# Thirteen of sixteen memory units as three rounded products of split operands

**Trace summary.** One profiled execution on the slowest core, in us unless ns is written; L12 is line 12 of the kernel. 1 busy time (PEld: TensorE's weight loads), 2 busy tenths in 40 slices (PEclk: granted clock), 3 DMA queues, 4 the chain that ended last, 5 costly groups with the idle time before them and its releaser, 6 DMA issues.

```text
span 623.9 us, 10601 instructions; the slowest of 8 cores (621.4 to 623.9 us)
## 1 busy us (share of the span) xinstructions
PE 603.5 (97%) x4392; PEld 569.6 (91%) x4392; DVE 266.3 (43%) x733; ACT 127.8 (20%) x296; POOL 18.7 (3%) x44
## 2 busy tenths in 40 slices
PE   3999999999989999999999999999999999999995
PEld 2889999999978887899987889999999999999995
DVE  3242221759848889825564321111113722222003
ACT  4103311231423331110247320000012200001000
POOL 3000000000000000000000000000001000000000
PEclk9999999999999999999999999999999999999998
DMA  8996787347376000064694466688988778878821
GB/s 237 307 312 195 264 246 215 98 143 266 135 145 175 2 0 1 1 239 152 199 343 148 130 209 206 214 267 271 304 265 276 238 264 279 273 269 268 269 101 38
DMA packets 39184, 124.19 MB, mean 199 GB/s; under 512 B 9272, under 2 KB 9912, under 8 KB 38624
## 3 DMA queue, kind: packets, MB, share of 16 engines
q1 hardware_dynamic: 39136, 123.51, 62.8%
HBM read 121.21 MB, written 2.28 MB: 198 GB/s over the span
## 4 chain that ended last, share of the span: by engine, by line
PE 94%; DVE 3%; DMA 1%; ACT 1%; issue 1%; SPq 0%; DVEq 0%
PE PS L508 47%; PE PS L913 7%; PE PS L635 6%; PE PS L649 6%; PE PS L522 5%; PE PS L531 5%; PE PS L683 3%; PE PS L587 2%; PE PS L618 2%; PE PS L695 2%; PE PS L666 2%; DMA w_raw<-in_weights 1%; PE PS L820 1%; PE PS L844 1%; PE PS L808 1%
## 5 line engine op out<-in xcount | busy, mean ns | idle before, releaser
L508 PE MATMUL PS<-A_own,w_raw 128*128 128x144 f32 (+1 forms) x1152 | 155.6, 293 | 0.0
L508 PEld LDWEIGHTS PS<-A_own,w_raw 128*128 128x128 f32 x1152 | 150.4, 190 | 1.6 <-issue 1.5
L508 PE MATMUL PS<-f_op,w_raw 128*128 128x144 f32 x704 | 87.0, 286 | 0.0
L508 PEld LDWEIGHTS PS<-f_op,w_raw 128*128 128x128 f32 x704 | 86.5, 190 | 0.4 <-issue 0.2
L1477 DVE SCALAR_TENSOR_TENSOR c_out<-ext,taps,c_out 128x174 f32<-128x174 f32 x240 | 76.7, 393 | 0.0
L913 PE MATMUL PS<-G_op,w_raw 128*128 128x144 f32 x352 | 43.3, 286 | 0.0
L913 PEld LDWEIGHTS PS<-G_op,w_raw 128*128 128x128 f32 x352 | 43.2, 190 | 0.0
L1676 DVE SCALAR_TENSOR_TENSOR ga<-g_th,PS 128x144 f32<-128x144 f32 x24 | 7.3, 304 | 81.1 <-PE PS L508 81.1
L522 PE MATMUL PS<-A_mem,w_raw 128*128 128x256 f32 x128 | 31.5, 406 | 10.5 <-DMA w_raw<-in_weights 10.5
L522 PEld LDWEIGHTS PS<-A_mem,w_raw 128*128 128x128 f32 x128 | 25.7, 205 | 14.3 <-issue 10.5
L531 PE MATMUL PS<-w_raw,A_mem 128*128 128x128 f32 x256 | 29.7, 277 | 0.0
(11 more groups left out here) (265 smaller groups left out, 764.2 us busy)
## 6 DMA issues: line engine op xcount, KB each, us to landing
w_raw<-in_weights SPq DMA_DIRECT2D x202, 512.0 KB, 4.7
w_raw<-in_x_rows SPq DMA_DIRECT2D x8, 512.0 KB, 7.9
A_hist<-in_x_chunks SPq DMA_DIRECT2D x7, 512.0 KB, 5.3
x_in<-in_x_chunks SPq DMA_DIRECT2D x3, 512.0 KB, 6.8
C_S<-in_state_c SPq DMA_DIRECT2D x1, 1028.0 KB, 9.5
out_state_s<-C_S SPq DMA_DIRECT2D x1, 1028.0 KB, 7.0
cache_kT<-in_cache_k SPq DMA_DIRECT2D x1, 1024.0 KB, 12.7
cache_v<-in_cache_v SPq DMA_DIRECT2D x1, 1024.0 KB, 11.9
```

Of the source, the lines that this page charges most:

```text
L508: last = nc.tensor.matmul(out_tile(out_no(u), width), raw(u)[:, k], moving(k), start=k == 0, stop=k == KT - 1)
```

**Old kernel.**

| | us |
|---|---|
| time, median of 3 runs (625.67 to 626.25) | 626.23 |
| the profiled execution's own time | 625.73 |
| its span, slowest core | 623.9 |
| PE busy | 603.5 (97%) |
| PEld busy | 569.6 (91%) |
| DVE busy | 266.3 (43%) |
| ACT busy | 127.8 (20%) |
| wait of PE for the first weights | 10.5 |
| first unit of the convolution inputs begins | 72.73 |

**Task.**

```python
def mem_kv(mem, g, w):
    kv = rms_norm(mem, g) @ w              # (256, 1024) @ (1024, 2048), float32
    mk, mv = jnp.split(kv, 2, axis=-1)
    return mk.reshape(B, MEM_LEN, XA_HEADS, XA_DH), mv.reshape(B, MEM_LEN, XA_HEADS, XA_DH)
...
xn = rms_norm(x, g_mix_pre)
q, k, v, o, ig, fg, glu, xq, gates = jnp.split(xn @ w_in, IN_SPLITS, axis=-1)
```

**Change tried.** Units 3 to 15 are multiplied as three rounded products (high x high, high x low, low x high). ScalarE copies each weight unit to a rounded high part, VectorE subtracts it to leave the low part; the memory tokens are split in the same way once. The values are computed four units at a time: 512 weight columns move for one half of the tokens. The norm steps of the chunks move to later units of the loop, those of VectorE come behind its low part, and history chunks are requested 6 units ahead of their squares instead of 3. VectorE's step for the token weights comes at unit 31 instead of 28. New tiles lie over tiles that are used later.

```diff
+SPLIT = 3
-NORM_AT = (None, None, 3, 4, 7, 9, 11, 13, 15, 17, 19)
+NORM_AT = (None, None, 5, 7, 9, 12, 15, 18, 21, 24, 27)
...
+        def high_half(u):
+            return hi_b[:, 3 if u == SPLIT else u - KT] if u == SPLIT or KT <= u < KT + 4 else hi_a[:, u % 4]
+        def low_half(u):
+            return lo_b[:, u - KT] if KT <= u < KT + 4 else w_low[:, raw_slot(u)]
...
             for u in range(RAW, NU):
-                for j in chunk_at(u, RAW - 3):
+                for j in chunk_at(u, RAW - 6):
...
+                if u >= SPLIT:
+                    pe.wait_ge(m_lowered, 2)
+                    pe.wait_ge(w_lowered, u - SPLIT + 1)
                 for k in range(KT):
...
+                    if u < SPLIT:
+                        last = nc.tensor.matmul(PS[:, bank(u), 0:MEM], raw(u)[:, k], A_mem[:, k], start=k == 0, stop=k == KT - 1)
+                        continue
+                    for i, (w, x) in enumerate(((high_half(u), m_hi), (high_half(u), m_lo), (low_half(u), m_hi))):
+                        last = nc.tensor.matmul(PS[:, bank(u), 0:MEM], w[:, k], x[:, k], start=k == 0 and i == 0, stop=k == KT - 1 and i == 2)
...
+            def mem_values(g, z):
+                n = KT + 4 * g + 2 * z
+                out_free(n)
+                pe.wait_ge(w_lowered, KT + 4 * (g + 1) - SPLIT)
+                w_hi = (hi_b, hi_a)[g]
+                w_lo = (lo_b, w_low[:, raw_slot(KT + 4):raw_slot(KT + 4) + 4])[g]
+                for k in range(KT):
+                    for i, (x, w) in enumerate(((m_hi, w_hi), (m_lo, w_hi), (m_hi, w_lo))):
+                        last = nc.tensor.matmul(PS[:, bank(n), :], x[:, k, P * z:P * (z + 1)], w[:, :, k], start=k == 0 and i == 0, stop=k == KT - 1 and i == 2)
+                last.then_inc(*((w_used, 4) if z else (mv_done, 1)))
...
                 elif u < GLU0:
-                    mem_values(u)
+                    if u % 2 == 0:
+                        mem_values((u - KT) // 4, (u - KT) // 2 % 2)
...
+            def weight_high(u):
+                if u < SPLIT or u >= GLU0:
+                    return
+                wait_loaded(act, u)
+                if u == KT + 3:
+                    act.wait_ge(w_used, SPLIT + 1)
+                if u >= KT + 4:
+                    act.wait_ge(w_used, u - KT + 1)
+                nc.scalar.copy(high_half(u), raw(u)).then_inc(w_high, 1)
...
+                nc.scalar.activation(mv[:, z, 4 * P * g:4 * P * (g + 1)], PS[:, bank(KT + 4 * g + 2 * z), :], ACT.Copy, scale=x_pow[:, z:z + 1]).then_inc(own_act, 2)
...
             for u in range(Q0):
                 for j in chunk_at(u):
                     squares(j)
+                weight_high(u + SPLIT + 2)
                 if KT <= u < GLU0:
-                    mem_values(u)
+                    if u % 2:
+                        mem_values((u - KT) // 4, (u - KT) // 2 % 2)
...
+            def weight_low(u):
+                if u < SPLIT or u >= GLU0:
+                    return
+                dve.wait_ge(w_high, u - SPLIT + 1)
+                nc.vector.tensor_tensor(low_half(u), raw(u), high_half(u).bitcast(F32), ALU.subtract).then_inc(w_lowered, 1)
+            for z in range(2):
+                dve.wait_ge(m_high, z + 1)
+                nc.vector.tensor_tensor(m_lo[:, :, P * z:P * (z + 1)], A_mem[:, :, P * z:P * (z + 1)], m_hi[:, :, P * z:P * (z + 1)].bitcast(F32), ALU.subtract).then_inc(m_lowered, 1)
+            weight_low(SPLIT)
             dve.wait_ge(ready, 3)
             chunk_var(0)
...
             for u in range(Q0):
+                weight_low(u + SPLIT + 1)
                 chunk_steps(u)
-                if u == GLU0 + 12:
+                if u == GLU0 + 15:
                     token_weights()
```

More of the change, by code:

```diff
@@ L249, in trunk @@
         sb("A_room", [P, KT, HIST + H * P])
+        s_wa = ExitStack()
+        hi_a = sb("hi_a", [P, 4, KT, P], F32R, s_wa)
+        s_wa.close()
         q_lo = sb("q_lo", [P, KT, H, P], F32R)
@@ L275, in trunk @@
         s_sq.close()
+        s_wb = ExitStack()
+        lo_b = sb("lo_b", [P, 4, KT, P], F32R, s_wb)
+        s_wb.close()
         sb("row_room", [P, 5, NROW])
@@ L309, in trunk @@
         s_t.close()
+        s_wc = ExitStack()
+        hi_b = sb("hi_b", [P, 4, KT, P], F32R, s_wc)
+        s_wc.close()
         sb("num_room", [P, 2 * H * E1 + KT * (V1 + NOWN)])
@@ L317, in trunk @@
         s_mix.close()
+        s_mh = ExitStack()
+        m_hi = sb("m_hi", [P, KT, MEM], F32R, s_mh)
+        s_mh.close()
         sb("cv_room", [P, KT, EXT + C_LEN])
@@ L320, in trunk @@
         mv = sb("mv", [P, 2, D])
+        s_ml = ExitStack()
+        m_lo = sb("m_lo", [P, KT, MEM], F32R, s_ml)
+        s_ml.close()
         q_T, k_T = sb("q_T", [P, KT, NOWN]), sb("k_T", [P, KT, NOWN])
@@ L333, in trunk @@
         w_gained = sem("w_gained")
+        w_high, w_lowered, m_high, m_lowered, mv_done = (sem(n) for n in ("w_high", "w_lowered", "m_high", "m_lowered", "mv_done"))
         n_sq, n_red, n_col, n_var, n_pow, n_diag, n_bc, n_scl, s_done, halved = (
@@ L521, in mem_keys @@
                         pe.wait_ge(mem_scl[1], k + 1)
-                    last = nc.tensor.matmul(PS[:, bank(u), 0:MEM], raw(u)[:, k], A_mem[:, k], start=k == 0, stop=k == KT - 1)
-                last.then_inc(w_used, 1)
[L525 to L533, removed]
+                    if u < SPLIT:
[3 more added lines that the diff above has]
+                        last = nc.tensor.matmul(PS[:, bank(u), 0:MEM], w[:, k], x[:, k], start=k == 0 and i == 0, stop=k == KT - 1 and i == 2)
+                last.then_inc(w_used, 1)
+            def mem_values(g, z):
[8 more added lines that the diff above has]
+                last.then_inc(*((w_used, 4) if z else (mv_done, 1)))
             def chunk_mean(j):
@@ L944, in _, with mem_high, mem_values @@
             squares(1)
-            nc.scalar.mul(cols[:, V_HEAD:V_LB + 1], cols[:, V_HEAD:V_LB + 1], 0.5).then_inc(halved, 1)
-            def mem_values(u):
-                wait_out(act, u)
-                if u == KT:
+            def weight_high(u):
[7 more added lines that the diff above has]
+                nc.scalar.copy(high_half(u), raw(u)).then_inc(w_high, 1)
+            def mem_high(z):
+                if z == 0:
+                    act.wait_ge(mem_scl[0], KT)
+                else:
+                    act.wait_ge(mem_scl[1], KT)
+                nc.scalar.copy(m_hi[:, :, P * z:P * (z + 1)], A_mem[:, :, P * z:P * (z + 1)]).then_inc(m_high, 1)
+            mem_high(0)
+            mem_high(1)
+            weight_high(SPLIT)
+            weight_high(SPLIT + 1)
+            nc.scalar.mul(cols[:, V_HEAD:V_LB + 1], cols[:, V_HEAD:V_LB + 1], 0.5).then_inc(halved, 1)
+            def mem_values(g, z):
+                if z:
+                    act.wait_ge(w_used, KT + 4 * (g + 1))
+                else:
+                    act.wait_ge(mv_done, g + 1)
+                if g == 0 and z == 0:
                     act.wait_ge(n_pow, 2)
-                for z in range(2):
-                    last = nc.scalar.activation(mv[:, z, P * (u - KT):P * (u - KT + 1)], PS[:, bank(u), P * z:P * (z + 1)], ACT.Copy, scale=x_pow[:, z:z + 1])
-                last.then_inc(own_act, 1)
+                nc.scalar.activation(mv[:, z, 4 * P * g:4 * P * (g + 1)], PS[:, bank(KT + 4 * g + 2 * z), :], ACT.Copy, scale=x_pow[:, z:z + 1]).then_inc(own_act, 2)
             def glu_value(k):
```

**After the run.** The edit saved 1.2% of the run time.

The changed kernel takes 618.25 us (617.36 to 619.15), the one before 625.95 us in the same session. The ratio is 0.9877 with a 95% interval of 0.9865 to 0.9888, so about 7.7 us are saved. The prediction was 617.7 us in a range of 615.4 to 620.8. In some executions of these kernels the cores of one or both dies ran at a lower granted clock and the whole took some 20 us or more longer; the ratios leave these out.

A forecast was written before the change was run, and what follows sets the result against it. The prediction took TensorE to bound the span, through the memory units' products. 626.2 us less 9.9 saved by split products plus 1.4 of waits gave 617.7 us, range 615.4 to 620.8.

The forecast's parts named there:

- What the split products save: Memory units' products on TensorE: five key units save 3.2 us, four value groups 6.7 us, together 9.9 us.
- two bounds: Key unit of 24 rounded 256-column products: 2.8 us at half price, about 3.0 with the fixed share undiminished; 2.9 taken.
- The rival, that the weight load keeps the pitch at 0.232 us: Key products of 256 columns cost as much as 512: 5.57 us a unit, about 631 us in all; slower had 0.05.
- The wait of 0.2 us at the means: Memory stage, at the means: another 0.2 us lost.
- an idle engine: Added 13 high copies of about 1.06 us and 13 subtractions of 1.22 us, claimed to fall on idle engines.
- The wait of 1.0 to 1.3 us before the second value group: Second value group: VectorE makes low parts 12 to 15 late, 6.5 us against 5.57, losing 1.0 to 1.3 us.
- The sum: Whole kernel: 626.2 us less 9.9 saved plus 1.4 of waits gives 617.7 us.
- That later stages move up whole: Stages after the memory units: with weights 11 units ahead, they start earlier by the whole saving.

**Why the prediction was right, and where its terms were off.**

**The main cause.** Three rounded products cost TensorE less than one full float32 product, and TensorE bounds the span. One product of 256 columns takes 0.117 us rounded and 0.432 us full, so a unit of the keys takes 2.82 us instead of 3.46; a pair of value units takes 5.6 to 5.7 us instead of 7.25. From the first product of unit 3 to the first of the convolution inputs, TensorE's own work falls from 48.1 to 38.4 us on every core, by 9.1 us through the products and by 0.6 because two means now come later. Of these 9.7 us its new waits take back 0.9 to 1.6, and 8.1 to 8.9 us reach the next stage. The whole kernel takes 618.25 us instead of 625.95. The runs bear it out: the moved norms and requests without the split products left the time where it was (ratio 0.9991, 0.9979 to 1.0004); splitting the values alone brought 0.9904, the keys alone 0.9953, both together 0.9877.

**What the split products save.** The prediction said 9.9 us, 3.2 by the keys and 6.7 by the values, the values from the 0.232 us of a rounded product of 512 columns in a later stage. (By its own 2.9 against 3.5 us a unit the keys' part is 3.0, so its sum was 0.2 us too high from the start.) With the changed order in all of them, units 3 to 15 take 47.56 us with full products, 44.50 with the keys split, and 38.4 with both split, waits left out: 3.1 us by the keys and 6.1 by the values, 9.1 in all. The value groups came out dearer than forecast, at 5.6 to 5.7 us each by the starts of their products for 5.57. The key product of 256 columns was the one without a row; 2.9 us a unit was assumed between two bounds, and it is 2.82, or 2.9 with the step to the next group. The rival, that the weight load keeps the pitch at 0.232 us, did not happen: the pitch is 0.117 us with a load for each.

**The wait of 0.2 us at the means.** This term, for which the prediction gave no working, missed: it is 0.7 us on five cores, 1.0 on two and 1.4 on core 7. The sum of squares of chunk 2 stands on VectorE behind the low part of unit 10. On the five cores VectorE is simply not through: it waits 2.5 us for the broadcast of the memory tokens' norm, until 23.4 to 24.5 us, and then scales key units (0.34 us) and makes low parts (1.13 us) without a gap up to that sum. The work that the prediction put on an idle engine was thus on the path here. On core 7 the low part waits for ScalarE's copy too, which stands behind the squares of that chunk and behind copies that waited for their weights: the copy ends at 33.58 us, the low part takes until 34.74, the sum until 36.22, and TensorE has been ready since about 34.9. Two runs show whose wait it is: with the values' copies and low parts gone it vanished on all cores, and with the sum put ahead of the low part it vanished on seven of eight, and units 3 to 15 took 38.4 us on six of them.

**The wait of 1.0 to 1.3 us before the second value group.** The prediction expected VectorE to be late there with two halves of chunk 2's scaling, a sum of squares and the last two low parts: 6.5 us against 5.57 us of TensorE's, which by itself makes 0.9. This term missed the other way: PE waits 0.2 us. VectorE's chain from the broadcast to the last low part is 45.85 to 51.82 us on core 7, 6.0 us. Four scalings overlap and take 1.03 to 1.1 us, not 4 x 0.338. And TensorE has 0.4 us more of its own work, as the next mean and chunk 3's broadcast stand behind the other half group, ahead of the wait (6.0 us from chunk 2's broadcast instead of 5.57).

**The sum.** The two waits were forecast at 1.4 us together and are 0.9 us on five cores, 1.3 on two and 1.6 on core 7. One was far too small, the other far too large, and the errors cancelled: that 617.7 us lay so near 618.25 is in part luck. What remains comes out without a rest. Fewer means between units 3 to 15 give 0.56 us and the products 9.1; the waits take 0.9 to 1.6, and 0.44 us come back where the moved means now stand, among the convolution inputs. That is 7.7 to 8.4 us by core, with 7.7 on core 7, the slowest.

**That later stages move up whole.** This held but for those 0.44 us: from the first convolution unit to the history slices it takes 39.54 us instead of 39.10, on every core, and the order alone shows the same 39.54. From there to the end both kernels take 512.3 to 513.2 us.

**What the order is for.** The prediction took the moved norms as given. With the norms at their old units and everything else of the change, the kernel takes 623.24 us: TensorE waits 3.4 to 5.1 us for the sum of squares, now behind the low part of unit 8, whose weights have just arrived. The granted clock falls to 0.50 in that, and the next key unit takes 4.5 to 5.4 us instead of 2.9.

**What to carry to other kernels.**

When TensorE bounds a float32 stage and other engines idle, three rounded products of split operands pay (0.82 of the cost of a full one at 256 columns, 2.82 us against 3.46, and 0.78 for 512 columns against 128, 5.6 to 5.7 us against 7.25), and the saving can be summed from pitches in the chain of waits. Then follow the new work on each in-order engine from where that engine is first let go, and not by its share of busy time: what stands behind a conversion of 1.22 us now arrives later, and the place of a small sum ahead of or behind it decided 0.7 to 1.4 us, and an earlier unit for the norms 4 to 5. A split and the order around it should be tried together; each alone shows another value than both.

**What the runs showed of the hardware.**

- A wait of TensorE of 1.35 us in the changed kernel left its granted clock at 1.00. One of 3.7 us, with the norms at their old units, dropped it to 0.50 for 6.8 us, from about 32.1 to 39.0 us on core 4, though products ran from 33.4 us on without a gap. The price was 5.22 us for a unit that takes 2.93 in the same view with the clock full, 2.3 us, over half of the wait once more. All eight cores of that run, with waits of 3.4 to 5.1 us, fell to 0.50. The Trainium skill, "TensorE: Matmul & The Clock Gate", section "What's actually happening", describes a gate with a throttled default state that activity releases, at 1.2 and 2.4 GHz; the two levels and the delayed return are what this trace shows. The clock of core 7 of the changed kernel, which waits from 34.9 to 36.3 us (the granted clock is the third number from the end):

```profile
35.00:36.00 1.00, 0.00 (x0) 0.00 (x0) 0.93 (x3) 0.81 (x1) 0.00 (x0) 1.00 1.07 336
36.00:37.00 1.00, 0.74 (x6) 0.74 (x7) 1.00 (x3) 0.73 (x2) 0.00 (x0) 1.00 0.89 320
37.00:38.00 1.00, 1.00 (x10) 1.00 (x10) 0.75 (x2) 1.00 (x2) 0.17 (x1) 1.00 1.08 315
```

- A rounded product with a weight load of its own costs by its columns: 0.117 us at 256 and 0.232 us at 512 (5.57 us for 24, drain included), with no fixed share to be seen. A quarter of a full product of 256 columns is 6.91 / 64 = 0.108 us, so the pitch of a rounded one is 8% over that.
